# First tile's root ahead of the halo, a new order of dense groups, copies and banks, and folding among the last gates

## The diff under test

- The scales are loaded first, the halo after the first piece of weights. VectorE and ScalarE finish the first tile's root and its 16 scaled chunks before they turn to the halo's norm; the first z group waits for each chunk by itself; the halo's z groups come last.
- In the slots q groups stand ahead of z and k groups; values 2 and 3 go to bank 0 and are copied by VectorE; VectorE copies the first groups ahead of its second multiply. All 8 pooling groups come behind the slots, with new banks (`P_BANK`) and another division between ScalarE and VectorE.
- Gate groups rotate over 8 banks instead of 5 (over 6 in the last tile).
- The second tile's tokens are loaded after weight piece 6 instead of 8, the tables after piece 9; the last weight piece is issued behind the second tile's square sums and the tables; the first tile's table exponentials come after gate 8 instead of 11.
- The 16 folding groups run one behind each gate group of the last tile, in banks 6 and 7, all copied by VectorE. The folded weights and the first residual rows are loaded behind the last gate store.

```diff
-SLOT = (...
-        ((("z", 5), ("q", 3)), ()),
-        ((("z", 6), ("q", 4)), (("z", 7), ("v", 1))),
-        ((("k", 0), ("q", 5)), ()),
-        ((("k", 1), ("v", 2)), (("q", 6),)),
-        ((("v", 3), ("p", 0)), (("q", 7), ("p", 1), ("p", 2))))
+        ((("q", 3), ("z", 5)), ()),
+        ((("q", 4), ("z", 6)), (("v", 1), ("z", 7))),
+        ((("q", 5), ("k", 0)), ()),
+        ((("q", 6), ("v", 2)), (("k", 1),)),
+        ((("q", 7), ("v", 3)), ()))
...
-U_SLOT0 = {6: (0, 1, 2), 7: (3, 4, 5, 6, 7)}
-SLOT_C = tuple(((("c", 2 * i), ("q", i)), (("z", i),) + more + (("c", 2 * i + 1),)) ...)
+U_SLOT0 = {6: (0, 1)}
+SLOT_N = tuple((first, tuple(g for g in rest if g[0] != "r")) for first, rest in SLOT)
-BANK = {(kind, j): 1 if kind in "qvr" else 0 for kind in "zqvkr" for j in range(8)}
-P_BANK = (0, 2, 3, 4, 0, 1, 2, 3)
+BANK = {(kind, j): 1 if kind in "qr" or (kind == "v" and j < 2) else 0 for kind in "zqvkr" for j in range(8)}
+P_BANK = (2, 3, 4, 1, 0, 2, 1, 3)
+P_ACT, P_DVE = (0, 3, 5, 6), (1, 2, 4, 7)
...
-FIRST = (("r", 0), ("r", "h"),
-         ("z", 0), ("z", 2), ("z", 4), ("z", 6), ("z", "h0"), ("z", 1), ("z", 3), ("z", 5), ("z", 7), ("z", "h1"),
+FIRST = (("r", 0), ("z", 0), ("z", 2), ("z", 4), ("z", 6), ("z", 1), ("z", 3), ("r", "h"),
+         ("z", 5), ("z", 7), ("z", "h0"), ("z", "h1"),
...
+        def gate_bank(t, c):
+            return c % 8 if t < nt - 1 else c % 6
...
+                for kc in range(8):
+                    if t == 0 and j == 0:
+                        e.wait_ge(v_uT, kc + 1)
+                    ins = e.matmul(bank(bk), lhsT=lhs(kc), rhs=wz[:, half, kc, :], start=(kc == 0), stop=(kc == 7))
...
             for c in range(16):
-                if c == 12:
-                    mean_squares(norm_no(1), 6)
+                if c == 9:
+                    mean_squares(norm_no(1), 7)
                 gate_group(0, c)
...
                 if t + 1 < nt:
                     for c in range(8):
-                        if ("p", c) not in last_p:
-                            pool_group(t + 1, c)
+                        pool_group(t + 1, c)
                     values(t, 3)
                     for c in range(16):
                         gate_group(t + 1, c)
+                        if t + 1 == nt - 1:
+                            cb_group(c, 6 + c % 2)
...
+            def v_copy(t, b, bk):
+                e.wait_ge(p_v, 2 + 4 * t + b + 1)
+                e.tensor_copy(out=Vr[:, kslot(1 + TB * t + b), :], in_=bank(bk)[:, 0:256]).then_inc(v_vb, 1)
...
                 for i, (first, rest) in enumerate(slots_of(t)):
                     mul_prev(t, i)
-                    mul_cur(t, i)
                     for g in first:
                         evict(g)
+                    mul_cur(t, i)
                     if i > 0 and i % 2 == 0:
                         attn_out(t, i // 2 - 1)
+                    for g in rest:
+                        evict(g)
                     if i % 2 == 0:
                         mul_meta(t, i // 2)
-                    for g in rest:
-                        evict(g)
...
+                if t == 0:
+                    for k in range(2, 8):
+                        uT_chunk(2, k)
+                if t == nt - 2:
+                    for n in range(16):
+                        fold(n)
...
             for i, (off, n) in enumerate(PIECES):
                 if i == 0:
-                    e.wait_ge(d_x[1], 16)
+                    e.wait_ge(d_x[0], 16)
...
-                if i == 10:
-                    e.wait_ge(d_x[3], 32)
+                if i == len(PIECES) - 1:
+                    square_sums(1)
+                    e.wait_ge(d_tc, 16)
...
+            e.dma_start(out=scl[:], in_=scl_d).then_inc(d_scl, 16)
             for q in range(4):
                 e.dma_start(out=xr[:, 2 * q:2 * q + 2, :], in_=xT_own[0, :, 2 * q:2 * q + 2, :]).then_inc(d_x[q], 16)
-            e.dma_start(out=scl[:], in_=scl_d).then_inc(d_scl, 16)
+            e.wait_ge(d_w[0], 16)
             e.dma_start(out=hp, in_=xT_pro).then_inc(d_hp, 16)
...
-            e.wait_ge(d_w[8], 16)
+            e.wait_ge(d_w[6], 16)
             load_x(1)
+            e.wait_ge(d_w[9], 16)
             e.dma_start(out=tabp, in_=tabp_d).then_inc(d_tp, 16)
...
             e.wait_ge(a_g, 16 * t + 16)
             e.dma_start(out=gates_d[t, :, 8:16, :], in_=G[:, 8:16, :]).then_inc(d_gs[1], 16)
+            e.wait_ge(p_q, 8 * nt)
+            for i in range(2):
+                e.wait_ge(d_cs[i], 64)
+            e.dma_start(out=slot_of("cb", 0), in_=comb_d).then_inc(d_r[1], 16)
+            e.wait_ge(p_cb, 16)
+            e.dma_start(out=H2[0], in_=x_own[0:TT, :].rearrange("(b p) d -> p b d", p=128)).then_inc(d_x2[0], 16)
```

More of the change, by code:

```diff
@@ L42 @@
         ((("z", 3), ("v", 0)), (("z", 4), ("r", 0))),
-        ((("z", 5), ("q", 3)), ()),
-        ((("z", 6), ("q", 4)), (("z", 7), ("v", 1))),
-        ((("k", 0), ("q", 5)), ()),
-        ((("k", 1), ("v", 2)), (("q", 6),)),
-        ((("v", 3), ("p", 0)), (("q", 7), ("p", 1), ("p", 2))))
-U_SLOT = {3: (0, 1), 4: (2, 3), 5: (4, 5), 6: (6, 7)}
[L50 to L57, removed]
@@ L58 @@
-U_SLOT0 = {6: (0, 1, 2), 7: (3, 4, 5, 6, 7)}
-SLOT_C = tuple(((("c", 2 * i), ("q", i)),
-                (("z", i),) + more + (("c", 2 * i + 1),))
-               for i, more in enumerate(((), (), (), (("v", 0), ("k", 0)), (("v", 1), ("k", 1)), (("v", 2),), (("v", 3),), ())))
+        ((("q", 3), ("z", 5)), ()),
[3 more added lines that the diff above has]
+        ((("q", 7), ("v", 3)), ()))
+U_SLOT = {3: (0, 1), 4: (2, 3), 5: (4, 5), 6: (6, 7)}
@@ L64 @@
+SLOT0 = tuple((first, tuple(g for g in rest if g[0] != "r") + ((("r", 0),) if i == 5 else ()))
+              for i, (first, rest) in enumerate(SLOT))
+U_SLOT0 = {6: (0, 1)}
+SLOT_N = tuple((first, tuple(g for g in rest if g[0] != "r")) for first, rest in SLOT)
 _AYO = [("a", i) for i in range(8)] + [("y", i) for i in range(8)] + [("o", i) for i in range(8)]
 LAST = tuple(((_AYO[3 * i], _AYO[3 * i + 1]), (_AYO[3 * i + 2],)) for i in range(8))
-BANK = {(kind, j): 1 if kind in "qvr" else 0 for kind in "zqvkr" for j in range(8)}
@@ L68 @@
-P_BANK = (0, 2, 3, 4, 0, 1, 2, 3)
-BANK.update({("p", c): P_BANK[c] for c in range(8)})
-BANK.update({("c", n): n % 2 for n in range(16)})
+BANK = {(kind, j): 1 if kind in "qr" or (kind == "v" and j < 2) else 0 for kind in "zqvkr" for j in range(8)}
+P_BANK = (2, 3, 4, 1, 0, 2, 1, 3)
+P_ACT, P_DVE = (0, 3, 5, 6), (1, 2, 4, 7)
 BANK.update({g: i % 2 for i, g in enumerate(_AYO)})
 def slots_of(t):
-    return SLOT0 if t == 0 else LAST if t == NT - 1 else SLOT_C if t == NT - 2 else SLOT
-FIRST = (("r", 0), ("r", "h"),
[1 row of a table removed]
+    return SLOT0 if t == 0 else LAST if t == NT - 1 else SLOT_N if t == NT - 2 else SLOT
@@ L83 @@
 FIRST_BANK = {g: n % 6 for n, g in enumerate(FIRST)}
-Z_FIRST = (0, 2, 4, 6, "h0", 1, 3, 5, 7, "h1")
+Z_FIRST = (0, 2, 4, 6, 1, 3, 5, 7, "h0", "h1")
 def build_program(nt=NT):
@@ L243, in build_program @@
                                                               S("act_ec"), S("act_ln"), S("act_den"), S("act_g"))
-        a_cb, a_up, a_s2, a_r2, a_sf, a_rf = (S("act_cb"), S("act_up"), S("act_s2"), S("act_r2"), S("act_sf"), S("act_rf"))
-        a_rs, a_v, a_pl = S("act_rs"), S("act_v"), S("act_pl")
+        a_up, a_s2, a_r2, a_sf, a_rf = (S("act_up"), S("act_s2"), S("act_r2"), S("act_sf"), S("act_rf"))
+        a_rs, a_v, a_pl, v_vb = S("act_rs"), S("act_v"), S("act_pl"), S("dve_vb")
         v_sq, v_uT, v_z, v_k, v_v = S("dve_sq"), S("dve_uT"), S("dve_z"), S("dve_k"), S("dve_v")
@@ L255, in norm_no @@
             return 0 if t == 0 else t + 1
-        def pool_bank(t, c):
-            return P_BANK[c] if 0 < t < nt - 1 else (2, 3, 4, 0, 1, 2, 3, 4)[c]
+        def gate_bank(t, c):
+            return c % 8 if t < nt - 1 else c % 6
         def uT_count(t):
@@ L317, in z_group @@
                 else:
-                    e.wait_ge(v_uT, 8 * (j // 4 + 1) if t == 0 else uT_count(t))
+                    if t > 0 or j > 0:
+                        e.wait_ge(v_uT, 8 * (j // 4 + 1) if t == 0 else uT_count(t))
                     lhs = lambda kc: UTT[:, t % 2, kc, (j // 2) * 128:(j // 2 + 1) * 128]
                 take(bk)
-                group(bank(bk), 8, lhs, lambda kc: wz[:, half, kc, :], p_z)
+                for kc in range(8):
+                    if t == 0 and j == 0:
+                        e.wait_ge(v_uT, kc + 1)
+                    ins = e.matmul(bank(bk), lhsT=lhs(kc), rhs=wz[:, half, kc, :], start=(kc == 0), stop=(kc == 7))
+                ins.then_inc(p_z, 1)
                 freed[bk] = (v_z, z_count(t, j))
@@ L337, in v_group @@
                 group(bank(bk)[:, 0:256], 8, lambda kc: UTT[:, t % 2, kc, b * 128:(b + 1) * 128], lambda kc: wv[:, kc, :], p_v)
-                freed[bk] = (a_v, 4 * t + b + 1)
+                freed[bk] = (a_v, 2 * t + b + 1) if b < 2 else (v_vb, 2 * t + b - 1)
             def pool_group(t, c):
```

(110 more changed lines are left out.)

1 line of the change is left out of this document (removed).

## What the kernel has to compute

```python
def hybrid_layer(h, ...):
    u = rms_norm(h, norm_mix_g)
    z_pool, z_q, z_k, z_v, z_gp, z_ga = split(u @ w_in)      # 1024, 1024, 256, 256, 1024, 1024
    pooled = multiscale_pool(z_pool)                          # windows 2/4/8/16, minus the token
    mixed = einsum("blgc,gcd->blgd", pooled, pool_w)          # 4 groups of 256
    y_pool = (mixed * pool_scale) @ w_pool_br
    y_attn = sliding_window_attention(q, k, v, sinks, rel_bias) @ w_attn_br   # window 128, 16/4 heads
    merged = sigmoid(z_gp) * y_pool + sigmoid(z_ga) * y_attn
    h = h + merged @ w_out
    u2 = rms_norm(h, norm_mlp_g)
    return h + square(relu(u2 @ w_up)) @ w_down               # D_FF 4096
# then rms_norm(h, norm_final_g), and the meta tokens are dropped
```

## Baseline

| | before |
|---|---|
| median of 3 runs | 1985.23 us |
| time of the profiled execution | 1986.61 us |
| its span, slowest core (all cores) | 1985.0 us (1974.7 to 1985.0) |
| TensorE matmul busy | 1902.8 us, 96% |
| VectorE busy | 598.1 us, 30% |
| ScalarE busy | 620.7 us, 31% |
| GpSimd busy | 436.7 us, 22% |
| chain that ended last | PE 86%, DMA 4%, ACT 4%, DVE 3%, issue 3% |
| TensorE busy, 0 to 40 us | 15.8 us |
| TensorE busy, 300 to 400 us (middle tiles) | 95.35 us |
| TensorE busy, 600 to 700 us (folding tile) | 88.89 us, granted clock 0.98 |

### One profiled run, no edit

One profiled execution on the slowest core, in us unless ns is written; L12 is line 12 of the kernel. 1 busy time (PEld: TensorE's weight loads), 2 busy tenths in 40 slices (PEclk: granted clock), 3 DMA queues, 4 the chain that ended last, 5 costly groups with the idle time before them and its releaser, 6 DMA issues.

```text
span 1985.0 us, 27527 instructions; the slowest of 8 cores (1974.7 to 1985.0 us)
## 1 busy us (share of the span) xinstructions
PE 1902.8 (96%) x9946; PEld 860.3 (43%) x9946; DVE 598.1 (30%) x879; ACT 620.7 (31%) x1050; POOL 436.7 (22%) x416
## 2 busy tenths in 40 slices
PE   5899999999999899999999999999999999999998
PEld 2434444444443343444444444444444444444443
DVE  4153525234252426132142142132133123113202
ACT  2364545445454444220410410311311311221221
POOL 1443031230300000410600510420420330240240
PEclk9999999999999999999999999999999999999999
DMA  9927475483843193746736646656556555563451
GB/s 179 221 70 137 112 171 96 117 148 86 192 86 128 53 292 145 275 170 212 254 137 246 221 161 229 215 189 215 189 193 221 203 212 183 212 219 149 148 192 43
DMA packets 45698, 343.52 MB, mean 173 GB/s; under 512 B 4352, under 2 KB 4352, under 8 KB 25856
## 3 DMA queue, kind: packets, MB, share of 16 engines
q1 hardware_dynamic: 36480, 306.81, 44.5%
q0 software_dynamic: 9088, 34.95, 11.5%
HBM read 322.16 MB, written 75.50 MB: 200 GB/s over the span
## 4 chain that ended last, share of the span: by engine, by line
PE 86%; DMA 4%; ACT 4%; DVE 3%; issue 3%; POOL 0%; SPq 0%; ACTq 0%; DVEq 0%; POOLq 0%
PE ps L292 53%; PE ps L504 22%; PE ps L468 5%; DMA wA<-w_in 3%; PE ps L418 2%; PE ps L380 1%; DMA XZ<-xT_own 1%; ACT HID L673 1%; PE ps L409 1%; PE ps L478 1%; DVE XZ L837 1%; PE ps L352 1%; ACT HID L679 1%; ACT HID L687 1%; ACT HID L685 0%
## 5 line engine op out<-in xcount | busy, mean ns | idle before, releaser
L292 PE MATMUL ps<-UTT,wA 128*128 128x512 bf16 x3776 | 832.5, 380 | 14.6 <-DMA wA<-w_in 5.8
L292 PEld LDWEIGHTS ps<-UTT,wA 128*128 128x128 bf16 x3776 | 366.6, 98 | 466.5 <-issue 35.8
L1164 POOL TENSOR_TENSOR HID<-UTT 128x512 bf16<-128x512 f32 x256 | 280.8, 1101 | 951.6 <-ACT UTT L815 951.6
L504 PE MATMUL ps<-wA,HID 128*128 128x512 bf16 x2048 | 447.9, 379 | 0.0
L815 ACT ACTIVATE UTT<-ps 128x512 f32<-128x512 f32 x256 | 152.9, 597 | 638.8 <-PE ps L292 633.4
L504 PEld LDWEIGHTS ps<-wA,HID 128*128 128x128 bf16 x2048 | 199.2, 98 | 235.0
L292 PE MATMUL ps<-wA,UTT 128*128 128x512 bf16 (+1 forms) x768 | 155.0, 351 | 20.9 <-DVE XZ L837 8.4
L885 DVE TENSOR_TENSOR G<-ps,G 128x512 bf16<-128x512 f32 x56 | 38.7, 691 | 283.6 <-PE ps L292 283.6
L863 DVE TENSOR_TENSOR HID<-HID 128x1024 bf16<-128x1024 bf16 x62 | 44.9, 724 | 243.7 <-ACT HID L673 243.6
L468 PE MATMUL ps<-wA,QO 128*128 128x512 bf16 x512 | 113.8, 379 | 4.3 <-DVE QO L902 3.4
L697 ACT ACTIVATE G<-ps 128x512 bf16<-128x512 f32 x128 | 75.2, 597 | 129.2 <-PE ps L292 129.1
(11 more groups left out here) (108 smaller groups left out, 1202.3 us busy)
## 6 DMA issues: line engine op xcount, KB each, us to landing
wA<-w_up_bf SPq DMA_DIRECT2D x32, 2048.0 KB, 9.3
wA<-w_dn_bf SPq DMA_DIRECT2D x32, 2048.0 KB, 7.8
XZ<-xT_own SPq DMA_DIRECT2D x32, 512.0 KB, 7.7
gates_s<-G SPq DMA_DIRECT2D x16, 1024.0 KB, 12.6
XZ<-x_own SPq DMA_DIRECT2D x8, 2048.0 KB, 10.0
wA<-w_comb SPq DMA_DIRECT2D x8, 2048.0 KB, 15.4
wA<-w_out_bf SPq DMA_DIRECT2D x8, 2048.0 KB, 9.8
out<-XZ SPq DMA_DIRECT2D x32, 512.0 KB, 10.9
```

The lines of the kernel that those rows point to most:

```text
L292: ins = e.matmul(out, lhsT=lhs(kc), rhs=rhs(kc), start=(kc == 0), stop=(kc == nk - 1))
L504: ins = e.matmul(bank(bk), lhsT=HID[:, kh * 16 + kc, b * 128:(b + 1) * 128], rhs=w[:, kc, :], start=(kh == 0 and kc == 0), stop=(kh == 1 a ...
L1164: e.tensor_tensor(out=HID[:, c, :], in0=rtmp[:, c % 4, :], in1=rtmp[:, c % 4, :], op=ALU.mult).then_inc(g_sq, 1)
```

## Timing with the edit

The kernel now needs 1.3% less time.

The kernel takes 1959.91 us (1956.95 to 1960.89), 25.1 us less than the 1984.99 us that the kernel before took beside it: a ratio of 0.9872, with a 95% interval of 0.9852 to 0.9891. Some executions fall into a slower state, at a lower granted clock on one die or both; the 1984.99 us is the median of four with one of them (2084.72 us) and 1984.76 us that of the other three, and ratios and all times of the experiments leave slow ones out. The profiled execution took 1960.89 us; its slowest core, core 4, has a span of 1959.2 us, the others 1945.8 to 1956.4.

The account below looks back on a forecast made before the run. TensorE, busy 96% of the span, was taken to bound the kernel, leaving only its idle gaps and slow clock to win. 5 + 12 + 7 - 1 - 2 = 21 us less gave 1964 us, between 1952 and 1979 with 8 in 10.

Parts of the forecast that it names:

- middle term: Middle tiles: regrouping, earlier copies and spread pooling banks remove about 2 us of TensorE waits a tile, six tiles, 12 us.
- the opening: Start of the kernel: earlier sums and an earlier first dense group, mostly waited out later at gate weights; counted as 5 us.
- the end: Last tile: folded weights and residual rows, loaded only after the last gates, cause 2 us of new waiting.
- an earlier root: Start of the kernel: with the scales loaded first, VectorE's sums follow the tokens; about 3.5 us less before the first root.
- an earlier first group: Start of the kernel: first dense group begins with the first chunk instead of all eight, attacking a 3.2 us wait.
- waited out: Up to 90 us: transfers at full share keep their volume, last weights go behind the tables, so an earlier start mostly waits.
- 5.8 us wait: Before the change, TensorE waits 5.8 us for gate weights until 90.6 us, with transfers at full share from 10 us.
- The folding term: Folding tile: folds among the gates, with two banks of their own, avoid waits for fold and pooling-channel copies; about 7 us less.
- 1 us given back: Folding among the gates: the first fold waits for the attention banks, returning 1 us.

## Review

### Why the prediction came out right, and where its terms did not

The prediction was a sum of 21 us less, 1964 us, with 1952 to 1979 us as the range; measured are 25.1 us less, 1959.91 us. Direction and size held. Of its terms the middle one was too small, the opening had the wrong sign in the median core, and the end had it in all.

**The main cause is the order in the slots.** A slot is a stretch of a tile's attention in which dense groups of the next tile (z, the pooling channels, then q, k and v) run between the scores. The prediction said that the kernel can win only gaps of TensorE, that these were waits for read-outs of the two PSUM banks which the dense groups share, and that another order of groups and copies removes them. With the slot order, the value copies, VectorE's order and the pooling banks all put back as before, and the rest of the change left in, the kernel took 1984.8 us, 1.0001 of the kernel before: these are worth 24.9 us, as much as the whole change brings, and what is left in nets to nothing. With the group order and the value copies alone put back it took 16.0 us more than the changed kernel, with VectorE's order alone 11.1 us more; how much of the 16.0 us is the order of the groups and how much the value copies no run shows. TensorE's waits for z copies between 140 and 600 us fell from 10.2 to 1.2 us, and those for value copies, 4.8 us before, went. The Trainium skill (Perfetto Trace Analysis, Matmuls) says that independent groups should rotate through different banks so that the read-out of one overlaps the matmuls of the next; the runs agree: with the old order and value copies put back two groups of one bank stood behind each other again, and a tile took 2.1 us more.

**The middle term was too small: 12 us, measured 19.2 us in the median core and 18.1 us on the slowest.** It was 2 us a tile for six tiles, taken from named waits of 2.8 us a tile. Tiles 2 to 5 gained 2.8 us each. Tile 0's slots gained 5.8 us, which a mean over 140 to 600 us doesn't hold, since it starts behind their beginning. The error was twofold: only 2 of the 2.8 us of waits were counted, and all tiles were taken as equal.

**The opening was right in part of its steps and wrong in its net.** The prediction counted 5 us for an earlier root and an earlier first group, and said that the start would mostly be waited out at the last weights, which now stand behind the tables. The root's matmuls did start 2.8 us earlier (3.5 us were forecast) and the first group 4.8 us, but not by the step that it named: the 3.2 us wait for the scaled chunks, to be attacked by a wait for each chunk, is still 3.0 us, and the other 2 us come from the halo's root, which no longer stands in front of the group. In the median core the first scores came 5.2 us later (102.87 to 108.05 us), and on the slowest core only 1.2 us earlier. The reason is the order of issue: the last piece is issued at 84.10 us, behind the second tile's square sums and the tables, TensorE waits 8.75 us for it, and the four gate groups behind it take 9.7 us instead of 6.9 at a fallen clock. With that piece issued right behind the one before it the kernel took 1947.1 us, 12.9 us less, and its first scores started at 96.85 us, 6.0 us before those of the kernel before. The step that failed is "waited out": it was taken as a limit on the gain, from the DMA's full share up to 90 us, while a later issue makes a new and longer wait. The prediction's 5.8 us wait was also the longest of all; in the same execution cores 3 and 6 had no wait for that piece, and their first scores came 7.9 and 6.7 us later after the change. Nor did it count the 2.4 us (0.8 to 2.7 us on seven cores) in which the first scores waited for gate read-outs behind the table exponentials; with these moved ahead that wait is gone. That the volume of transfers binds the opening is not refuted altogether: with the earlier piece the last table landed 5 us later, 1.0 us before its use on the slowest core, and ScalarE waited 0.9 us for it on another. With first scores at 97 us it comes close to binding; at 108 us it was the late issue.

**The folding term was about right as a number, with a wait that was not seen.** It was 7 us less and 1 us given back. The 1 us is there: 1.2 us for the attention's write-out. The slots of that tile fell by 20.8 us, the gates grew by 11.9 us, 9.0 us in all in the median core; on the slowest 4.1 us. 3.7 us of that is the slot order and no folding at all (the tile's slots without folding take 56.91 us in the old order, 53.22 in the new), so on the slowest core the folding's new place brings 0.4 us. What the prediction missed is that the folded rows go out through two buffers: a copy waits for the store of two pairs back, VectorE up to 7.1 us and TensorE 5.2 us in all, because stores of which seven in eight took 2.3 to 2.9 us in the slots (core 0) take up to 10.7 us among the gates (core 4), at times of a full DMA share. With three buffers the stretch takes 35.99 us on every core, against 37.8 to 44.5 us.

**The new waiting at the end, 2 us, did not come.** The first use of the folded weights was put some 18 us behind the last gates, and it came 19 us behind them, at 719.43 us. Their load is issued at 706.20 us and lands in 9.6 us (kernel after, transfers from 690 to 775 us: issuing queue, count, KB, us to landing):

```profile
wA<-w_comb SPq DMA_DIRECT2D x1, 2048.0 KB, 9.6
...
wA<-w_out_bf SPq DMA_DIRECT2D x1, 2048.0 KB, 22.7
```

It is in time with 3.7 us to spare; the 15.4 us of the prediction was the median of eight loads of the kernel before, which took 13.9 to 25.1 us in other company. The last tile's slots even gained 2.7 us, which the prediction did not count: the order of VectorE's work acts there too, and with that order alone put back they take 62.63 us again.

So the total is near for a reason (the main term had the right cause) and by luck: on the slowest cores 6.1 us too little in the middle (12 against 18.1) and 4.7 us too little at the end stand against 3.8 us too much for the opening (5 against 1.2) and 1.9 us too much for the folding (6 against 4.1). In the median core the opening was off by 10.2 us.

### What to carry to other kernels

Where few PSUM banks are shared, look at which groups stand behind each other in one bank, and at what the engine that empties it does first; alternate the groups, and let the emptying engine copy before it does work that nobody waits for yet. A piece of data on the path must not be issued behind data that is needed later, even if the transfers are saturated: here order of issue set the opening, and once it was mended the volume came within 1 us of holding ScalarE up. Before work with stores is moved, look at what else is moving in its new place and how many buffers stand behind the stores. Read every wait on all cores and not on the slowest alone, and give a tile that differs (first, last) a row of its own.

### What was not expected

- A wait for one transfer of 8.75 us cost 11.5 us: granted clocks of 0.71 and 0.77 in the two 10 us slices around it, and 1.00 in both once the wait was gone.
- Issuing the last weights ahead of the tables let the last table land 5 us later (88.8 against 83.6 us) and still delayed nothing on the slowest core: its exponential started at 89.80 us, against 90.81 us with the tables first.
- Stores of 256 KB of folded rows took 2.3 to 11.3 us, over the eight cores, so that one stretch of the same instructions was 37.8 us on one core and 44.5 us on another; with one more buffer it was 35.99 us on all eight.
